# Two of six key parts and three value chunks of the decode cache issued by GpSimd in place of SyncE

**Trace summary.** The page is one execution under the profiler, slowest core; times in us unless marked ns, Lnnn a source line. Parts: engine busy times, 40 slices in busy tenths (PEclk is TensorE's granted clock), DMA queues, the critical chain, the costliest instruction groups (busy, mean ns, idle before and its releaser), DMA issues.

```text
span 1412.0 us, 31623 instructions
## 1 busy us (share of the span) xinstructions
PE 1365.9 (97%) x13967; PEld 807.7 (57%) x13967; DVE 394.1 (28%) x793; ACT 163.3 (12%) x435; POOL 130.4 (9%) x153
## 2 busy tenths in 40 slices
PE   9999999999997999999998999999989999999997
PEld 7887888888875577335443345336433345336443
DVE  5135446464568734010110120110110120011111
ACT  4000000001333632000100000000100000000201
POOL 3022422221001520000000000000000000000000
PEclk9999999999998999999999999999999999999999
DMA  9967765546356794999999999999999999999995
GB/s 323 357 283 298 269 240 181 190 164 222 117 185 204 216 320 167 394 383 410 425 407 426 426 409 426 425 405 409 425 407 425 425 419 413 426 389 392 426 426 214
DMA packets 95121, 475.57 MB, mean 337 GB/s; under 512 B 9945, under 2 KB 35721, under 8 KB 70144
## 3 DMA queue, kind: packets, MB, share of 16 engines
q1 hardware_dynamic: 92855, 467.57, 83.7%
q0 software_dynamic: 2128, 5.99, 1.4%
HBM read 469.64 MB, written 12.71 MB: 342 GB/s over the span
## 4 chain that ended last, share of the span: by engine, by line
PE 82%; DMA 11%; DVE 3%; SPq 2%; ACT 1%; issue 1%; POOL 0%; DVEq 0%; ACTq 0%
PE banks L1226 33%; PE banks L1292 14%; PE banks L814 12%; PE banks L832 7%; PE banks L891 5%; DMA ring<-in_w_moe_gate 4%; DMA ring<-in_w_moe_up 3%; DMA ring<-in_w_moe_down 2%; PE banks L1153 2%; PE banks L1340 2%; SPq L494 1%; PE banks L981 1%; PE banks L996 1%; PE banks L1012 1%; PE banks L1071 1%; DMA ring<-in_w_pool 1%
## 5 line engine op out<-in xcount | busy, mean ns | idle before, releaser
L1226 PE MATMUL banks<-ring,arena 128*32 128x512 f32 (+1 forms) x5376 | 518.8, 540 | 4.7 <-DMA ring<-in_w_moe_gate 3.2
L1226 PEld LDWEIGHTS banks<-ring,arena 128*32 128x32 f32 x5376 | 181.4, 110 | 318.3 <-issue 308.2
L1292 PE MATMUL banks<-ring,arena 128*32 128x256 f32 x4704 | 263.4, 383 | 14.3 <-DMA ring<-in_w_moe_down 11.8
L1292 PEld LDWEIGHTS banks<-ring,arena 128*32 128x32 f32 x4704 | 151.1, 111 | 119.7 <-DMA ring<-in_w_moe_down 18.7
L814 PE MATMUL banks<-hT,ring 128*128 128x264 f32 x896 | 200.8, 387 | 0.0
L814 PEld LDWEIGHTS banks<-hT,ring 128*128 128x128 f32 x896 | 170.6, 190 | 28.7
L2131 DVE TENSOR_TENSOR xT<-banks,xT 128x264 f32<-128x264 f32 x56 | 24.2, 433 | 454.2 <-PE banks L1340 454.2
L832 PE MATMUL banks<-arena,ring 128*128 128x264 f32 x448 | 102.6, 391 | 3.1 <-DVE xT L1662 3.1
L832 PEld LDWEIGHTS banks<-arena,ring 128*128 128x128 f32 x448 | 86.4, 193 | 18.3 <-DVE xT L1662 3.5
L2145 DVE TENSOR_TENSOR arena<-arena,banks 128x512 f32<-128x512 f32 (+1 forms) x42 | 24.0, 594 | 245.5 <-PE banks L1226 245.5
L676 POOL TENSOR_TENSOR arena<-arena,wn 128x1024 f32<-128x1024 f32 x32 | 60.9, 1925 | 197.7 <-DMA arena<-in_cache_kv 197.7
(11 more groups left out here) (332 smaller groups left out, 820.2 us busy)
## 6 DMA issues: line engine op xcount, KB each, us to landing
ring<-in_w_moe_gate SPq DMA_DIRECT2D x64, 1792.0 KB, 20.9
ring<-in_w_moe_up SPq DMA_DIRECT2D x64, 1792.0 KB, 19.4
ring<-in_w_moe_down SPq DMA_DIRECT2D x32, 2048.0 KB, 19.4
ring<-in_w_moe_down SPq DMA_DIRECT2D x32, 1536.0 KB, 21.6
arena<-in_cache_kv SPq DMA_DIRECT2D x64, 256.0 KB, 9.4
ring<-in_cache_kv SPq DMA_DIRECT2D x128, 128.0 KB, 2.2
ring<-in_w_ffn_gate SPq DMA_DIRECT2D x7, 2048.0 KB, 12.9
ring<-in_w_ffn_up SPq DMA_DIRECT2D x7, 2048.0 KB, 13.2
```

What stands on the lines that cost most here:

```text
L1226: last = mm(banks[CT * q:CT * (q + 1), 2 * t + part, 0:PART_W[part]], xe[:, c, CT * t:CT * (t + 1)], cols.rearrange("p (j s e) -> p s j e" ...
L1292: last = mm(banks[CT * q:CT * (q + 1), 6 + place // 2, 256 * (place % 2):256 * (place % 2 + 1)], mh[:, t, at:at + CT], w[:, r, 256 * h:256 ...
```

**Starting point.**

| | us |
|---|---|
| median of three runs | 1414.2 |
| profiled execution | 1414.97 |
| its span | 1412.0 |
| TensorE matmul busy | 1365.9 (97%) |
| VectorE busy | 394.1 (28%) |
| ScalarE busy | 163.3 (12%) |
| GpSimd busy | 130.4 (9%) |

**Task.**

```python
def nsa_sample(h, past, win_buf, w_in, w_cmp_k, w_cmp_v, w_o):
    ...
    q, kv, gates = nsa_project(h, w_in)
    ...
    full = jnp.concatenate([past, kv[:, :, :4]], axis=1)
    kc = compress(full[:, :, 0], w_cmp_k)
    vc = compress(full[:, :, 1], w_cmp_v)
    ks = to_slc_blocks(full[:, :, 2])
    vs = to_slc_blocks(full[:, :, 3])
    ...
    win = jnp.concatenate([win_buf, kv[:, :, 4:6]], axis=1)
    ...
    o = nsa_attend(q, gates, q_pos, kc, vc, ks, vs, win[:, :, 0], win[:, :, 1], w_pos)
# in reference(), for the decode tokens:
            past = cache_kv[j, page_table]
            past = past.reshape(page_table.shape[0], -1, 4, N_KV_HEADS, HEAD_DIM)
```

**Change tried.** Key parts 1 and 3 (32 pages) and value chunks 1, 3 and 5 (24 pages) are issued in GpSimd's program, the keys ahead of its stores and the values between the stores and the scaling of the decode weights. GpSimd reads each page number itself; SyncE still reads its 32 early numbers. Keys get six semaphores of their own, so the count that TensorE waits for on an even chunk of values no longer holds the keys of that slot.

```diff
+        key_in = [sem(f"key_in{p}") for p in range(6)]
...
+        POOL_CHUNKS = (1, 3, 5)
...
-            return 16 * (TS if VALUE_CHUNK[k] < NPAGE else 1) + (part_value(k // 2) if k % 2 == 0 else 0)
+            return 16 * (TS if VALUE_CHUNK[k] < NPAGE else 1)
...
+        def page_id(eng, b, n):
+            at = b * NPAGE + n
+            return eng.value_load(pages[0:1, at:at + 1], min_val=0, max_val=cache_kv.shape[1] - 1)
...
+        def value_chunk(eng, k, early):
...
+                    pid = early[c][b] if c < len(early) else page_id(eng, b, c)
+                    src = cache_kv[0, bass.ds(pid, 1)].rearrange("o t s k d -> (o t) (s k d)")
+                    eng.dma_start(dst[:, b], src[:, 3 * KVW:4 * KVW]).then_inc(kv_in[k], 16)
...
             sp.wait_ge(gu_ps, FS * NG)
-            key_part(0)
-            sp.wait_ge(down_ps, NC * NG)
-            key_part(1)
-            for p in range(2, 5):
+            key_part(sp, 0)
+            for p in (2, 4):
                 sp.wait_ge(proj_ps, 4 * (p - 1))
-                key_part(p)
+                key_part(sp, p)
             sp.wait_ge(proj_ps, N_PROJ - 1)
-            key_part(5)
-            early = [[page_id(b, c) for b in range(TS)] for c in range(EARLY_IDS)]
+            key_part(sp, 5)
+            early = [[page_id(sp, b, c) for b in range(TS)] for c in range(EARLY_IDS)]
             for k in range(12):
-                if k % 2 == 0:
-                    sp.wait_ge(sc_done, 2 * (k // 2 + 1))
-                value_chunk(k)
+                if k in POOL_CHUNKS:
+                    continue
+                sp.wait_ge(sc_done, 2 * (k // 2 + 1))
+                value_chunk(sp, k, early)
...
             add_squares(1, NC - 1)
+            gp.wait_ge(small_in, 3 * 16)
+            gp.wait_ge(down_ps, NC * NG)
+            key_part(gp, 1)
+            gp.wait_ge(proj_ps, 8)
+            key_part(gp, 3)
             gp.wait_ge(nat_act, 9)
...
+            for k in POOL_CHUNKS:
+                gp.wait_ge(sc_done, 2 * (k // 2 + 1))
+                value_chunk(gp, k, ())
             gp.wait_ge(dec_sum, 1)
...
-                    dve.wait_ge(kv_in[2 * p], part_value(p))
+                    dve.wait_ge(key_in[p], part_value(p))
```

More of the change, by code:

```diff
@@ L467, in build, with load_pages, key_part @@
         block = ctx.enter_context(nc.Block())
+        def page_id(eng, b, n):
+            at = b * NPAGE + n
+            return eng.value_load(pages[0:1, at:at + 1], min_val=0, max_val=cache_kv.shape[1] - 1)
+        def load_pages(eng, b, half, dst, c0, c1, done):
+            for n in range(4):
+                pid = page_id(eng, b, half * 4 + n)
+                src = cache_kv[0, bass.ds(pid, 1)].rearrange("o t s k d -> (o t) (s k d)")
+                eng.dma_start(dst[:, n], src[:, c0:c1]).then_inc(done, 16)
+        def key_part(eng, p):
+            piece, j = divmod(p, 2)
+            for i in range(4):
+                b = 2 * i + j
+                if piece < 2:
+                    load_pages(eng, b, piece, kpart[p][:, i], 2 * KVW, 3 * KVW, key_in[p])
+                else:
+                    eng.dma_start(kpart[p][:, i], state_win[0, b, :, 0].rearrange("(c p) k d -> p c (k d)", p=P)
+                                  ).then_inc(key_in[p], 16)
+        def value_chunk(eng, k, early):
+            c = VALUE_CHUNK[k]
+            dst = vchunk[k].rearrange("p (b n) -> p b n", b=TS)
+            if c < NPAGE:
+                for b in range(TS):
+                    pid = early[c][b] if c < len(early) else page_id(eng, b, c)
+                    src = cache_kv[0, bass.ds(pid, 1)].rearrange("o t s k d -> (o t) (s k d)")
+                    eng.dma_start(dst[:, b], src[:, 3 * KVW:4 * KVW]).then_inc(kv_in[k], 16)
+            else:
+                rows = slice(P * (c - NPAGE), P * (c - NPAGE + 1))
+                eng.dma_start(dst, state_win[0, :, rows, 1].rearrange("b p k d -> p b (k d)")).then_inc(kv_in[k], 16)
         @block.sync
@@ L484, in _ @@
             sp.dma_start(g_row[96:P, :], bc(norm_mix[0], 0, 32)).then_inc(g_in, 16)
[L486 to L517, removed]
             def out_tile(n):
@@ L563, in _ @@
                         sp.wait_ge(comp_summed, 2 * (m - 2))
-                    load_pages(m // 2, m % 2, stage[m % 3], 0, 2 * KVW, stage_in[m % 3])
+                    load_pages(sp, m // 2, m % 2, stage[m % 3], 0, 2 * KVW, stage_in[m % 3])
                 if t == 8:
```

**Outcome.** The kernel needs nearly the same time, 0.37% more.

The changed kernel takes 1419.36 us, the median of eight runs (1417.43 to 1423.45), and the kernel before 1414.47 us in the same comparison. The ratio is 1.0037 with a 95% interval of 1.0022 to 1.0052: slower by 3.1 to 7.4 us. The profiled execution of the change has a span of 1417.9 us, 5.9 us over the 1412.0 of before.

The account below looks back on a forecast made before the run. The prediction took TensorE's chain, which sets the start of the expert stage, as the bound. Its wait of 5.4 us for GpSimd's late scaling was added to the kernel before: 1414.2 + 5.4 = 1419.6 us, range 1413.6 to 1431.

Parts of the forecast that it names:

- The main cause: On GpSimd, 24 value pages (32.4 us) precede the decode scaling, which then runs 451.8 to 453.0; TensorE waits 5.4 us.
- No gain from SyncE: SyncE reaches output weights and expert tiles earlier, but nobody waits for the moved pages: no gain counted.
- The cost of a page: On GpSimd, 1.35 us a value page: 0.51 for the transfer, about 0.64 for the number, 0.2 for the address.
- The start: GpSimd's first moved value chunk waits for two of TensorE's four rounds and starts at about 419.4.
- the wait is the whole loss: TensorE's chain sets the expert stage's start, so its 5.4 us wait at the weight columns reaches the end: 1419.6 us.
- The way to no loss: GpSimd spends 1.0 us or less a page, scales by 444.6, time stays 1414.2 us; within 0.2% given 0.27.

**Why the prediction was right in its direction and cause, and wrong in two terms.**

**The main cause was named.** The kernel became slower because GpSimd now issues 24 value pages, 1.155 us each, ahead of its scaling of the decode weights, and TensorE's weight columns need that scaling. The prediction said so: nobody waits for the moved pages, the scaling comes late, and TensorE waits at the columns. In the trace the scaling moved from 441.39 to 448.36, and TensorE, which had no gap there before, waited 1.77 us for it. The kernel went from 1414.47 to 1419.36 us, ratio 1.0037 (1.0022 to 1.0052). The runs show the cause: with 16 value pages in place of 24 on GpSimd the ratio was 0.9996, with 32 it was 1.0088, and with the 24 in place but their numbers read ahead of time, so that they were done before the scaling, it was 1.0002. With nothing moved, but 51 idle reads of page numbers in front of the scaling, it was 1.0029 (1.0012 to 1.0046).

**No gain from SyncE: right.** The prediction counted nothing for SyncE's coming free. SyncE issued the output weights 13 us earlier (469.73 in place of 482.77), and the output projection started later all the same, 517.11 in place of 511.55: in both kernels VectorE released it, and not the weights.

**The cost of a page was mis-sized.** The prediction took 1.35 us a page. That stood above SyncE's own pace for a whole page with number and address, 1.16 us in the kernel before. Measured are 1.155 us on GpSimd: 0.54 us for the transfer (taken as 0.51), about 0.56 for the number (0.64) and 0.05 for the address (0.2). The last two are differences to the run with the numbers read ahead, where a page cost 0.59 us (14.23 us for 24 pages). The Trainium skill, DMA: Bandwidth & Descriptors, section "Latency and other measured facts", puts the floor of a `tensor_load` at about 600 ns; the 0.56 us of a whole read here lie under it, and so do the records of the load instruction in the trace, 0.29 us on GpSimd. The start was as forecast: GpSimd's first read began at 419.46, expected at 419.4. The 24 pages then end at 448.3 in place of 451.8, and the wait is 1.77 us, a third of the 5.4 us forecast.

**That the wait is the whole loss was wrong, and made up for it.** The prediction added the wait to the time and nothing else. The loss was 3.1 to 7.4 us by the interval, with a wait of 1.77 us in the profile. In the profiled executions 2.22 us of the 5.9 were spent between the prompt scores and the first values, on the wait and on a longer stretch at half clock behind it, and 3.20 us between there and the output projection, where the granted clock fell to 0.63 and 0.67 in two windows of 4 us that stood at 1.00 before. So 1419.6 was near the measured 1419.36 by luck, two errors against each other: a wait 3.6 us too long, and a clock loss left out. The kernel with 51 idle reads lost at least 1.7 us by its interval with a wait of 0.61 us in its profile, and the mean granted clock was 0.9846 over the eight runs of the change and 0.9865 to 0.9880 in kernels without a wait; both point to a late scaling that costs more than its wait. What is not settled is how much, and by what way: a longer half-clock stretch behind the scores, and one stretch of 1.6 us after 500, also stood in profiles of kernels with no wait for GpSimd, whose ratios were 0.9994 and 1.0002, and with 32 pages the loss of 9.3 to 15.6 us does not tell whether any of it came on top of the wait of 11.31.

**The way to no loss was a close call.** The prediction put it at 1.0 us or less a page, done by 443.4. At 1.155 us the 24 pages missed TensorE's start by under 2 us. With 16 pages GpSimd stood idle for 2.47 us ahead of the scaling and was done with it at 442.22, 5 us before TensorE's columns.

**What to carry to other kernels.**

Before moving issue work to an idle engine, look for the first instruction of that engine behind the new place on which the bound engine waits, and measure the room there. Here it was the 27 us from GpSimd's first read at 419.5 to the latest start of the scaling at 446.4, 1.20 us before TensorE's columns: about 23 pages of 1.155 us, where 24 were put. A transfer whose address is read from memory costs the engine the read as well; read the numbers while it is idle, and the same pages fit (0.59 us each, ratio 1.0002). When a forecast total is met, check its terms: here a wait that was too large stood in for a loss, most likely of clock, that was left out.

**What the runs showed of the hardware that was not expected.**

TensorE's granted clock fell from 1.00 (2.4 GHz) to 0.50 (1.2 GHz) in the change without any idle time of TensorE before it. Windows of 2 us show it (stretch, its length, busy time and count of TensorE's matmuls, of its weight loads, of VectorE, ScalarE and GpSimd, then the granted clock, DMA share and GB/s):

```profile
496.00:498.00 2.00, 2.00 (x20) 1.46 (x18) 1.93 (x5) 1.09 (x4) 0.00 (x0) 1.00 1.01 424
498.00:500.00 2.00, 2.00 (x34) 1.25 (x34) 1.41 (x6) 1.92 (x6) 1.75 (x4) 1.00 1.04 437
500.00:502.00 2.00, 2.00 (x24) 1.16 (x18) 1.43 (x5) 2.00 (x10) 1.16 (x3) 0.75 0.95 406
502.00:504.00 2.00, 2.00 (x18) 1.67 (x16) 0.13 (x1) 0.14 (x1) 1.01 (x2) 0.50 1.02 430
```

What TensorE ran just before the fall:

```profile
498.90 1.93 PE L1089 MATMUL banks<-arena 8*32 8x256 f32 x32
```

These are 32 matmuls on 8 partitions with 32 columns of weights each. The kernel before ran the same 32 at 496.54 and kept 1.00, and the kernel with 32 value pages fell at the same place of its work (the same 32 at 510.07, then 0.58 in 512 to 516, busy for all 4 us). The second fall of the change, at about 511.5, came behind a gap of 2.45 us; the kernel before had the same gap and did not fall.

The Trainium skill, TensorE: Matmul & The Clock Gate, Part 1, says that "the default state is throttled, and activity releases the throttle". The 0.50 behind TensorE's gap of 5.47 us that ended at 445.00, and the 1.00 from 456 on, agree with that; the fall at 501 came while TensorE had work in every window, 2.00 of 2.00 us.

In eight profiles, one of each kernel, the time from the first values to the output projection was 59.5, 61.1 or 62.7 us with none, one or two stretches at half clock between about 500 and 516, so each cost 1.6 us. Eight runs of the unchanged kernel spread over 5.7 us (1410.65 to 1416.31). In 29 other runs of it the nine with a mean granted clock of up to 0.985 took 1418.7 us on average, and the six at 0.989 or more 1414.0.
